# Reordering VectorE and GpSimd work at group ends, and the opening's conditioning steps, in a hybrid SSD and MoE decoder block

## What was changed

In the opening (`phase_start`) the load of the first projection weights is issued ahead of conditioning tile 12 instead of 20, and their rounding stands ahead of the reading of the dt projection. The sums over the four partial rows are four matmuls of four columns instead of sixteen of one. No conditioning step stands between the transposes of h any more: tiles 8 to 23 are all used behind the dt projection, and the two halves of the first product stand apart. In `phase_ssd` VectorE takes the low part of the first branch weights ahead of `y_gate(2)`, and GpSimd begins its sums of squares when all four `yl` are made.

```diff
 (phase_start, SyncE)
-                if n == ADA_TILES - 4:
+                if n == KT + ADA:
                     for i in range(2):
                         sp.dma_start(w_first["first_raw"][:, i], ...).then_inc(first_in[i], 16)
 (ScalarE)
+            for i in range(2):
+                act.wait_ge(first_in[i], 16)
+                act.activation(w_first["first_hi"][:, i], w_first["first_raw"][:, i], ACT.Copy).then_inc(first_hi_made, 1)
             for b in range(2):
                 act.wait_ge(raw_done, b + 1)
...
-            for i in range(2):
-                act.wait_ge(first_in[i], 16)
-                act.activation(w_first["first_hi"][:, i], w_first["first_raw"][:, i], ACT.Copy).then_inc(first_hi_made, 1)
 (VectorE)
-            dve.wait_ge(mod_b_in, 16 * QUADS)
-            mod_add(0)
             dve.wait_ge(dt_done, 1)
...
-            mod_add(1)
             dve.wait_ge(dec_made, 2)
...
+            dve.wait_ge(mod_b_in, 16 * QUADS)
+            mod_add(0)
+            mod_add(1)
 (TensorE)
-            for j in range(2 * KT):
-                q, at = j // 4, j % 4 * P
-                mm = pe.matmul(ps_cols[:, 256 + j:257 + j], mod_first[:, at:at + P], kept.ident[:, q * 32:q * 32 + 1],
+            by_part = ps_cols[:, 256:256 + 2 * KT].rearrange("p (q m) -> p m q", q=QUADS)
+            for m in range(HALF // P):
+                mm = pe.matmul(by_part[:, m, :], mod_first[:, m * P:(m + 1) * P], kept.ident[:, 0::32],
                                start=True, stop=True)
...
+            def first_half(b):
+                pe.wait_ge(first_lo_made, 1)
+                for k in range(KT):
+                    half = slice(b * HALF, (b + 1) * HALF)
+                    mm = product(pe, (ps_cols, ps_ada[1])[b][:], w_first["first_hi"][:, 0, k, :],
+                                 w_first["first_lo"][:, 0, k, :], hT_hi[:, k, half], hT_lo[:, k, half],
+                                 k == 0, k == KT - 1)
+                mm.then_inc(first_done, 1)
...
                 if k >= 2:
                     raw_step(k - 2)
-                ada_step(KT + k)
...
             mm.then_inc(dt_done, 1)
-            for n in range(2 * KT, 2 * KT + 4):
+            for n in range(KT, KT + ADA):
                 ada_step(n)
+            first_half(0)
             pe.wait_ge(a_made, 1)
             (cumulative sums)
-            ada_step(2 * KT + 4)
             (transposes of acs)
-            for n in range(2 * KT + 5, ADA_TILES):
+            for n in range(KT + ADA, 2 * KT + 2):
                 ada_step(n)
-            pe.wait_ge(first_lo_made, 1)
             pe.wait_ge(mod_made, 1)
-            (both halves of the first product)
+            first_half(1)
+            for n in range(2 * KT + 2, ADA_TILES):
+                ada_step(n)
 (phase_ssd, GpSimd)
                 add_skip(TT - 1)
+                pool.wait_ge(yl_made, g * NX + NX)
                 for j in range(NX):
                     pool.wait_ge(sq_made, g * NX + j + 1)
 (VectorE)
                     if j == 0:
                         z_gate(NX - 1)
+                        if not last:
+                            lo(branch_tile(0, last))
                     if j + 2 < NX:
                         y_gate(j + 2)
-                lo(NPROJ + 1)
-                if not last:
-                    lo(branch_tile(1, last))
+                lo(branch_tile(1, last))
```

## The program it belongs to

```python
mod = jax.nn.silu(c) @ ada_w[l] + ada_b[l]                     # conditioning: 1024 x 6144 weights
sh1, sc1, g1, sh2, sc2, g2 = jnp.split(mod[:, None, :], 6, axis=-1)
h = rmsnorm(x, norm1_g[l]) * (1.0 + sc1) + sh1
x = x + g1 * mixer(h, ...)
h = rmsnorm(x, norm2_g[l]) * (1.0 + sc2) + sh2
x = x + g2 * hier_moe(h, ...)
...
def mixer(h, ...):
    proj = h @ w_in                        # pool | z | x,B,C | dt | gates
    y_ssd = ssd_branch(z, xbc, dt_raw, ...)
    u = g_pool * (y_pool @ w_branch_pool) + g_ssd * (y_ssd @ w_branch_ssd)
    return u @ w_out
...
def ssd_branch(z, xbc, dt_raw, ...):
    dt = jax.nn.softplus(dt_raw + dt_bias)
    y = ssd_chunked(xs * dt[..., None], dt * A, Bm, Cm) + d_skip[:, None] * xs
    y = y.reshape(b, s, SSD_INNER) * jax.nn.silu(z)
    return rmsnorm(y, ssd_norm_g)
```

## The kernel as it stood

| | us |
|---|---|
| time before, median of 3 (lowest, highest) | 2016.1 (2014.93, 2018.36) |
| profiled execution, its own time | 2018.97 |
| profiled execution, span | 2017.1 |
| PE busy, PEld busy | 1864.7 (92%), 1235.3 (61%) |
| DVE busy, ACT busy, POOL busy | 928.2 (46%), 518.9 (26%), 489.6 (24%) |
| 20 to 40 us: PE busy of 20 us; granted clock; DMA | 5.62; 0.57; 0.94, 377 GB/s |
| 80 to 100 us: the same | 12.14; 0.83; 0.74, 286 GB/s |
| 100 to 120 us: the same | 18.91; 1.00; 0.44, 143 GB/s |
| 251 to 259 us: the same, of 8 us | 0.13; 0.65; 0.05, 16 GB/s |
| 259 to 263 us: the same, of 4 us | 4.00; 0.50; 0.71, 209 GB/s |
| 267 to 271 us: the same, of 4 us | 4.00; 1.00; 0.00, 0 GB/s |

### Profiler output for the unedited kernel

How to read it: one execution, slowest core, us unless ns; L and a number is a source line. 1 busy time by engine, 2 the same in 40 slices (tenths; PEclk the granted TensorE clock), 3 DMA queues, 4 the chain that set the end, 5 groups by cost and what they waited for, 6 DMA issues and landing times. The chain is left out here.

```text
span 2017.1 us, 25375 instructions
## 1 busy us (share of the span) xinstructions
PE 1864.7 (92%) x8941; PEld 1235.3 (61%) x8941; DVE 928.2 (46%) x1155; ACT 518.9 (26%) x946; POOL 489.6 (24%) x475
## 2 busy tenths in 40 slices
PE   4899989989998999889999999896899999999993
PEld 1378768867886787668788888685433333333331
DVE  1566746683667466737513222644323233233233
ACT  2424512441244125313411211411011111111112
POOL 0013610460055006300000000100344444444441
PEclk7899989999998999989999999896799999999997
DMA  8723221312131213121122121534999999799995
GB/s 339 274 89 90 73 76 43 94 60 74 50 102 66 63 42 126 64 88 48 49 70 73 52 72 31 191 136 168 418 408 368 395 398 397 274 387 398 401 378 177
DMA packets 176957, 358.30 MB, mean 178 GB/s; under 512 B 16916, under 2 KB 100580, under 8 KB 173796
## 3 DMA queue, kind: packets, MB, share of 16 engines
q1 hardware_dynamic: 153572, 304.15, 40.4%
q0 software_dynamic: 14064, 28.77, 5.2%
q10 hardware_dynamic: 9232, 24.14, 3.7%
HBM read 335.21 MB, written 29.90 MB: 181 GB/s over the span
## 5 line engine op out<-in xcount | busy, mean ns | idle before, releaser
L1901 PE MATMUL p_up<-p_ring,p_xT 128*64 128x512 f32 x1504 | 334.9, 598 | 0.7 <-ACT p_xT L1802 0.7
L104 PE MATMUL p_pair<-p_hT_hi,p_first_hi 128*128 128x512 f32 x576 | 239.8, 416 | 4.0 <-DVE p_acc L860 2.4
L1901 PEld LDWEIGHTS p_up<-p_ring,p_xT 128*64 128x64 f32 x1504 | 104.4, 137 | 197.8 <-issue 196.7
L106 PE MATMUL p_pair<-p_hT_hi,p_first_lo 128*128 128x512 f32 x576 | 224.7, 390 | 0.0
L105 PE MATMUL p_pair<-p_hT_lo,p_first_hi 128*128 128x512 f32 x576 | 224.7, 390 | 0.0
L1912 PE MATMUL p_y<-p_w,p_sT 128*64 128x512 f32 x768 | 175.4, 598 | 1.0 <-ACT p_sT L1810 1.0
L1845 DVE SCALAR_TENSOR_TENSOR p_th<-p_th,p_up 128x256 f32<-128x256 f32 x47 | 19.8, 421 | 335.5 <-ACT p_th L1806 335.5
L104 PE MATMUL p_pair<-p_hT_hi,p_w_hi 128*128 128x512 f32 x384 | 150.9, 393 | 3.1 <-DVE p_w_lo L1149 3.1
L105 PE MATMUL p_pair<-p_hT_lo,p_w_hi 128*128 128x512 f32 x384 | 150.5, 392 | 0.0
L106 PE MATMUL p_pair<-p_hT_hi,p_w_lo 128*128 128x512 f32 x384 | 150.4, 392 | 0.0
L1854 DVE COPY p_w<-p_ring 128x1024 f32<-128x1024 f32 x188 | 130.7, 695 | 37.3 <-PE p_y L1912 37.1
(11 more groups left out here) (345 smaller groups left out, 3157.3 us busy)
## 6 DMA issues: line engine op xcount, KB each, us to landing
p_ring<-in_w SPq DMA_DIRECT2D x384, 512.0 KB, 15.3
p_ada<-in_ada_w SPq DMA_DIRECT2D x24, 1024.0 KB, 7.4
p_first_raw<-in_w_in SPq DMA_DIRECT2D x40, 512.0 KB, 3.9
p_seg<-acs_rows ACTq DMA_DIRECT2D x32, 512.0 KB, 4.2
p_raw<-in_w_in SPq DMA_DIRECT2D x24, 512.0 KB, 3.9
p_x<-in_x SPq DMA_DIRECT2D x16, 512.0 KB, 10.9
p_first_raw<-in_w_branch_ssd SPq DMA_DIRECT2D x16, 512.0 KB, 3.3
p_exp_l<-exp_rows ACTq DMA_DIRECT2D x56, 128.0 KB, 3.0
```

The lines of the kernel that those rows point to most:

```text
L104: pe.matmul(out, hi, rhs_hi, start=start, stop=False)
L106: return pe.matmul(out, lo, rhs_hi, start=False, stop=stop)
L1901: mm = pe.matmul(ps_up[h * BLOCK:(h + 1) * BLOCK].rearrange("t (m n) -> t m n", m=2), xT[:, k % 4, k // 4], w[:, :, h], start=(k == 0), st ...
```

## Expected

TensorE was taken to bound the group ends, waiting for the low part of the first branch weights and for `yl`. Sum: 2016.1 - 30 (first three groups) - 5 (last group) + 2 (opening) = 1983 us, range 1976 to 1993.

## On the chip

Change in run time: -1.7%.

The changed kernel takes 1983.7 us, median of 4 (1980.89 to 1985.57), beside 2017.21 us for the kernel before (4 runs, the three of the median 2016.1 among them). The ratio is 0.9834, 95% interval 0.9817 to 0.9851: 33.5 us less. The profiled execution has a span of 1982.1 us, where the one before had 2017.1 us.

The account below looks back on a forecast made before the run.

Parts of the forecast that it names:

- group ends: First three group ends: TensorE's waits for the low part of the branch weights go, 7.9 + 2.2 us each, about -30 us.
- The forecast's other way: Strongest opposing case: opening 20 us later, held-back sums slow VectorE 6 us per group, 2024 us; chance of slower 0.03.
- The clock behind the wait: In 259 to 263 us, behind TensorE's wait, granted clock 0.50 costs about 2.2 us more per wait.
- The last group: Last group's end: the wait for its first `yl` is cut by 2.1 us, the others go, about -5 us.
- The opening: Opening: dt projection ends some 11 us earlier, but late weight loads end the stage near 112 us, not 111: +2 us.
- the pace of the last loads: Opening: twelve 1 MB loads at 2.5 to 2.8 us each, 377 GB/s; last conditioning step near 107 us.
- a low clock behind the barrier: At the opening's end: TensorE idle and its clock low, counted within the opening's +2 us.

## Review

### Why the prediction was right, and which term was short

**The main cause: group ends.** The prediction said that TensorE waited at the end of the first three groups for the low part of the branch weights, because VectorE's queue was stretched by GpSimd's sums of squares and the weight split stood last in it; it gave -30 us for them. That holds, and it is why the kernel is faster. The wait of 24.1 us on the weight split is gone and the SSD stage went from 770.7 to 734.3 us. With both edits at the group ends undone and the new opening kept, the wait was back at 23.6 us, the SSD stage took 771.9 us and the kernel 2021.1 us instead of 1983.7. These 36 to 37 us are the whole gain, and more than the measured 33.5.

**Two edits, one wait.** The prediction priced the two edits together and didn't ask what each is worth. With GpSimd's wait alone the kernel took 1987.6 us, with the early weight split alone 1987.9 us, with both 1983.7 us. VectorE had about 8 us too much to do before TensorE ran out of projection. GpSimd's wait takes the stretch out of its queue. The early weight split lets TensorE begin before the queue is done, since it then needs one `yl` only every 2.8 us of products (12 matmuls of 0.23 us). Either is nearly enough for the first three groups: 2.6 us of waits were left there with GpSimd's wait alone, none on `yl` or the weight split with the early split alone. That one leaves the last group nearly as it was, with 6.1 us of waits on `yl` (6.9 before).

**What stretches the queue.** A `yl` split, which is VectorE taking the low part of the gated y, takes 1.28 us alone and 3.45 us when a 2.41 us GpSimd sum began 0.04 us ahead of it. The two lengths nearly add: 2.41 - 0.04 + 1.28 = 3.65 us. The Trainium skill, page "SBUF — State Buffer", section "SBUF: two separate sides", calls the port pair shared by VectorE and GpSimd "an exclusive lock, not a bandwidth split", held by whichever instruction starts first, where VectorE's has two SBUF inputs. This case agrees, within 0.2 us. The forecast's other way, that the sums held back would slow VectorE under the branch products, didn't come about: TensorE waited 2.4 us for the adding up of these products before and after.

**The clock behind the wait.** The prediction took 2.2 us more per wait from the granted clock of 0.50 in the 4 us that followed. With no wait the clock stays at 1.00 there. The forecast left out that the last group had such a stretch as well: behind its wait of 4.0 us the clock was 0.59 for 4 us, and the first seven branch products took 3.1 us; behind the wait of 1.9 us that is left it is 1.00, and they take 1.7 us. The waits that vanished sum to 24.1 + 6.9 - 2.7 = 28.3 us. Three times 2.2 us and once 1.4 us of clock make 36.3, and the stage gained 36.4 us. That the sum fits so well is chance, as the stage varied by 2.1 us between traces with the same code in it.

**The last group.** Forecast: about -5 us, the first wait cut by 2.1 us and the others gone. Measured: its waits fell from 6.9 to 2.7 us. The first, 4.0 us, fell to 1.9 us as forecast; one of the others stayed, with 0.8 us. With the 1.4 us of clock that makes -5.6 us.

**The opening.** Forecast: all of TensorE's savings there are lost, because no slot comes free before the dt projection ends and twelve loads of 1 MB then set the pace, so +2 us. The direction and the mechanism hold. The DMA engines were 1% busy from 52 to 68 us (80% before), the first of the twelve loads was issued at 68.9 us (forecast near 70), and the stage ended at 113.5 us instead of 111.6. The opening alone, with the old group ends, measured +2.7 us (0.8 to 4.6). With the new group ends kept and the old opening put back the kernel took 1979.0 us, 4.7 us less than the changed one. With four conditioning steps put back among the transposes instead, so that the DMA engines are 64% busy from 52 to 68 us, it took 1978.9 us. So the opening's edits are better left out, or made with these four steps in place.

**The term that was mis-sized** is the pace of the last loads. The prediction gave each 2.5 to 2.8 us at 377 GB/s. That was so for earlier ones (starts of the steps at 83.07, 85.88 and 88.33 us), but the last three steps started at 99.16, 102.79 and 106.53 us, 3.6 to 3.7 us apart, while at 0.99 busy the engines moved 292 GB/s instead of 426. So the last step was done near 108.5 us, not 107, and the stage ended at 113.5 us, not 112. In the three other traces with the same opening the last two steps were 3.3 to 3.5 us apart, and the stage ended at 111.0, 112.0 and 114.2 us, so the forecast of 112 us lies inside the spread of one opening's traces. In all four the stores of `acs_rows`, `small_by_group` and `exp_rows` were issued beside the last loads. The prediction saw these stores nowhere; that they slow the loads is likely and was not tested. It also counted a low clock behind the barrier as part of its +2. The clock was low there (0.61 in 114 to 118 us), but the SSD stage took 734.3 us behind it and 734.7 us behind the old opening, so that cost doesn't show, nor is it excluded by a stage that varies by 2.1 us.

Put together, -36.4 in the SSD stage, +1.9 in the opening and -0.5 elsewhere make the -35.0 us of the two profiled spans; the forecast sum was -33 us and its 1983 us stands beside 1983.7 measured. A part of that closeness is luck: the group ends were forecast 1.4 us too small, the opening, timed, cost 2.7 or 4.7 us rather than 2, and the kernel before itself measured between 2016.1 and 2019.0 us from one series to the next.

### What to carry to other kernels

When a queue of small vector work stands between two stretches of matmuls, compare two moments: when the queue ends, and when TensorE needs each piece. Two edits that each make room under the same slack don't add up, so measure them apart before keeping both. And moving work that frees load slots behind other work can idle the DMA engines for longer than TensorE saves: look at the DMA share of the stretch that you empty, and at which small stores will run beside the last loads. A change in several parts can hide a part that costs: here the whole gained 33.5 us, and it would have gained more without the opening.

### What the runs showed of the hardware

DMA engines that are fully busy don't always move the same. While the last 1 MB loads of the opening shared the engines with stores of 16 to 32 KB (`exp_rows`, `acs_rows`) and one of 512 KB, throughput at 0.99 to 1.00 busy was 292 to 348 GB/s, against 424 to 426 GB/s for loads alone from 84 to 96 us. The Trainium skill, page "DMA: Bandwidth & Descriptors", section "Rules for kernel authors", says that many small transfers, under 64 KB, are mostly overhead. This case is in line with that but doesn't show it: from 72 to 76 us, before any of these stores was issued, the engines moved only 336 GB/s at 1.00 busy, and no run moved the stores away from the loads.

The opening varies from run to run in ways that the edits don't explain: with the same code it ended at 111.0, 112.0, 113.5 and 114.2 us in the four traces of the new one. The same sixteen sums over partial rows took 0.35 us a pass in the trace of the kernel before and 0.25 us in that of the kernel with both group-end edits and the old opening, at a granted clock of 0.50 and 0.70 in 42 to 46 us, and the old opening ended at 111.6 us in one and 108.9 us in the other. Why the clock differs between executions of the same code wasn't settled; a difference of 2 us in the opening needs timed runs, not one trace.
